# A hybrid diffusion step: the context tile's convolution gate, output product and mixing done beside the expert selection

**Profiler page.** How to read it: one execution, slowest core, us unless ns; L and a number is a source line. 1 busy time by engine, 2 the same in 40 slices (tenths; PEclk the granted TensorE clock), 3 DMA queues, 4 the chain that set the end, 5 groups by cost and what they waited for, 6 DMA issues and landing times.

```text
span 2051.9 us, 32841 instructions
## 1 busy us (share of the span) xinstructions
PE 1979.9 (96%) x12823; PEld 1718.2 (84%) x12823; DVE 1166.4 (57%) x1618; ACT 748.6 (36%) x863; POOL 260.8 (13%) x272
## 2 busy tenths in 40 slices
PE   6999999999999999999999995899999999999995
PEld 4898989899999999999999884677777777777774
DVE  5655546485553232332111557887777777777766
ACT  7622221231111121121111432465556555555555
POOL 1010101010000000000000123111221111112215
PEclk9999999999999999999999997899999999999997
DMA  9011111225553111112332847768888778888888
GB/s 337 22 52 47 42 46 54 102 64 152 151 151 118 42 40 41 41 52 64 90 94 94 303 154 299 295 209 319 317 306 313 271 289 318 318 318 315 307 302 226
DMA packets 180679, 362.85 MB, mean 177 GB/s; under 512 B 11644, under 2 KB 101748, under 8 KB 179732
## 3 DMA queue, kind: packets, MB, share of 16 engines
q1 hardware_dynamic: 161552, 302.34, 40.7%
q0 software_dynamic: 18976, 59.81, 9.8%
q10 hardware_dynamic: 100, 0.03, 0.0%
HBM read 319.11 MB, written 43.03 MB: 176 GB/s over the span
## 4 chain that ended last, share of the span: by engine, by line
PE 86%; issue 4%; DVE 4%; DMA 3%; POOL 1%; ACT 1%; SPq 1%; POOLq 0%; DVEq 0%; ACTq 0%
PE ps L1003 11%; PE ps L1004 11%; PE ps L1005 11%; PE ps L1291 8%; PE ps L1293 8%; PE ps L1300 8%; PE ps L1309 7%; PE ps L1025 3%; PE ps L1026 3%; PE ps L1027 3%; PE ps L1207 2%; PE ps L1208 2%; PE ps L1209 2%; PE ps L1074 1%; PE ps L1075 1%
## 5 line engine op out<-in xcount | busy, mean ns | idle before, releaser
L2363 DVE TENSOR_TENSOR e_lo<-raw,e_hi 128x2048 fp32r<-128x2048 f32 x192 | 439.3, 2290 | 88.1 <-ACT e_hi L1750 88.1
L1750 ACT CAST e_hi<-raw 128x2048 fp32r<-128x2048 f32 x192 | 367.0, 1913 | 208.5 <-PE ps L1300 208.5
L1003 PE MATMUL ps<-h_hi,w_hi 128*128 128x384 f32 x936 | 313.9, 335 | 0.0
L1005 PE MATMUL ps<-h_hi,w_lo 128*128 128x384 f32 x936 | 313.1, 334 | 0.0
L1004 PE MATMUL ps<-h_lo,w_hi 128*128 128x384 f32 x936 | 313.1, 334 | 0.0
L1919 DVE TENSOR_TENSOR w_lo<-w_raw,w_hi 128x1024 fp32r<-128x1024 f32 x64 | 78.1, 1220 | 206.9 <-ACT w_hi L1473 206.0
L1003 PEld LDWEIGHTS ps<-h_hi,w_hi 128*128 128x128 f32 x936 | 175.8, 188 | 3.3 <-issue 3.3
L1004 PEld LDWEIGHTS ps<-h_lo,w_hi 128*128 128x128 f32 x936 | 175.8, 188 | 0.0
L1005 PEld LDWEIGHTS ps<-h_hi,w_lo 128*128 128x128 f32 x936 | 175.8, 188 | 0.0
L1291 PE MATMUL ps<-e_hi,x_hi 128*128 128x512 f32 x512 | 159.7, 393 | 0.2 <-ACT x_hi L1756 0.2
L1293 PE MATMUL ps<-e_lo,x_hi 128*128 128x512 f32 x512 | 157.9, 389 | 0.0
(11 more groups left out here) (315 smaller groups left out, 3311.9 us busy)
## 6 DMA issues: line engine op xcount, KB each, us to landing
raw<-in_w_gate_dram SPq DMA_DIRECT2D x64, 1024.0 KB, 8.0
raw<-in_w_up_dram SPq DMA_DIRECT2D x64, 1024.0 KB, 13.9
raw<-in_w_down_dram SPq DMA_DIRECT2D x64, 1024.0 KB, 10.3
w_raw<-in_w_in_dram SPq DMA_DIRECT2D x48, 512.0 KB, 4.0
ada_k<-in_w_ada_dram SPq DMA_DIRECT2D x32, 512.0 KB, 4.5
merged_d<-merged POOLq DMA_DIRECT2D x16, 576.0 KB, 4.5
ada<-in_w_ada_dram SPq DMA_DIRECT2D x7, 1024.0 KB, 15.3
ret_part<-merged_d POOLq DMA_DIRECT2D x8, 576.0 KB, 4.0
```

Source lines behind the costliest of these rows:

```text
L1003: pe.matmul(out, w_hi[:, slot, k, :], xh, start=(k == 0), stop=False)
L1005: mm = pe.matmul(out, w_lo[:, slot, k, :], xh, start=False, stop=(k == KD - 1))
L1750: act.copy(e_hi[u % 4][:].rearrange("p k n -> p (k n)"), raw[(u + 8) % 12][:].rearrange("p k n -> p (k n)"))\
L2363: dve.tensor_tensor(e_lo[u % 4][:].rearrange("p k n -> p (k n)"), raw[(u + 8) % 12][:].rearrange("p k n -> p (k n)"), e_hi[u % 4][:].rearr ...
```

**Starting point.**

| what | value |
|---|---|
| median of three runs | 2052.39 us |
| profiled execution, its own time | 2053.58 us |
| its span in the profile | 2051.9 us |
| granted TensorE clock, mean | 0.987 |
| PE busy | 1979.9 us, 96% |
| DVE busy | 1166.4 us, 57% |
| ACT busy | 748.6 us, 36% |
| POOL busy | 260.8 us, 13% |
| chain that ended last | PE 86%, issue 4%, DVE 4%, DMA 3% |
| HBM read, written | 319.11 MB, 43.03 MB |

**Computes.**

```python
y_conv = (cb * u) @ w_conv_o
merged = sigmoid(ga) * y_ret + sigmoid(gb) * y_conv      # ga, gb = columns of h @ w_in
m = merged @ w_o
x = x + g1 * rmsnorm(m, n_post_mix)
h = rmsnorm(x, n_pre_ffn) * (1.0 + sc2) + sh2

# expert_choice_ffn(h), for context and latent tokens apart; 16 experts
cap = 2 * t // 16                                        # 16 context rows, 128 latent rows
aff = softmax(hf @ w_router, axis=-1)
vals, idx = top_k(aff.T, cap)
xs = hf[idx]
hid = silu(xs @ w_gate) * (xs @ w_up)
out = hid @ w_down * vals[..., None]
y = zeros_like(hf).at[idx.reshape(-1)].add(out)
```

**Patch.** The sixteen products of the convolution's output stage are made for the 1024 latent columns alone, in two blocks of 512 columns. The context's 128 columns are kept in fp32 (`h_ctx`, `z_ctx`) and multiplied in plain fp32 with unsplit weights in eight units of two blocks (`ctx_block`). These blocks take the place of the context tile's mixing behind the mixing of the last latent tile, and run on into the selection; the context's mixing comes behind them. Its normalisation, turns, routing and selection, and the context products of the first expert, are made within the first expert, the products at its end. The fillers `keep_busy` of the selection are gone. The zeros that the experts' sums start from are written earlier. The core of the diff, in the order SyncE, GpSimd, TensorE, ScalarE, VectorE:

```diff
+CTX_SLOT = [8, 11, 9, 10, 8, 11, 9, 10]
+CTX_UNITS = len(CTX_SLOT)
...
+        h_ctx, z_ctx = at("h_ctx", A_DECAY + SL, [P, KD, P]), at("z_ctx", A_DECAY, [P, KD, P])
+        w_ctx = [at(f"w_ctx{j}", CTX_SLOT[j] * 2 * SL, [P, KD, 2 * P]) for j in range(CTX_UNITS)]
...
+            def load_ctx(j):
+                src = cols2(w, COL_GB * P + 2 * P * j) if j < 4 else cols2(w_conv_o[0], 2 * P * (j - 4))
+                sp.dma_start(w_ctx[j][:], src).then_inc(block_in[j % 4], 16)
...
             sp.wait_ge(wo_lo_done, KD)
-            for u in (0, 3):
-                load_unit(0, u, True)
+            load_ctx(0)
+            load_ctx(1)
...
+            sp.wait_ge(m_made, NT - 2)
+            sp.dma_start(m_ctx[:], merged_d[:, :, 0:P].rearrange("k p n -> p k n")).then_inc(m_in[0], 16)
+            sp.wait_ge(m_made, NT - 1)
+            load_ctx(2)
+            load_ctx(3)
+            sp.wait_ge(projected, ctx_made(0))
+            load_ctx(4)
+            sp.wait_ge(projected, ctx_made(1))
+            load_ctx(5)
+            sp.wait_ge(x1_sq, LAT_TILES)
+            sp.dma_start(flip[:], small_tab[:, N_SMALL:N_SMALL + 2 * P + 3]).then_inc(late_in, 16)
+            sp.wait_ge(projected, ctx_made(2))
+            load_ctx(6)
+            sp.wait_ge(projected, ctx_made(3))
+            load_ctx(7)
+            sp.wait_ge(tabs_ready, 2)
+            sp.dma_start(g2n_d.rearrange("w (k p) -> (w k) p", p=P), g2_row[:]).then_inc(g2_row_moved, 16)
+            sp.wait_ge(projected, ctx_made(4))
+            load_unit(0, 0, True)
+            sp.wait_ge(projected, ctx_made(5))
+            load_unit(0, 3, True)
             sp.wait_ge(m_made, NT)
             load_unit(0, 1, True)
+            sp.dma_start(tabs_c[:], tabs[:, 0:5:2, :]).then_inc(tabs_in[0], 16)
+            sp.dma_start(x_res_c[:], xp).then_inc(xr_in[0], 16)
             load_unit(0, 2, True)
-            for u in range(4, 12):
+            for u in range(4, 8):
                 load_unit(0, u, True)
...
+            sp.wait_ge(parts_made, NT)
+            sp.wait_ge(ctx_scaled, 3)
+            load_unit(0, 8, True)
+            load_unit(0, 9, True)
+            sp.wait_ge(x1_stored[0], 16 * 5)
+            load_unit(0, 10, True)
+            sp.wait_ge(h2_stored[0], 16 * 5)
+            load_unit(0, 11, True)
...
+            pool.tensor_tensor(h_ctx[:], h_hi[:, :, 0:P].bitcast(F32), h_lo[:, :, 0:P].bitcast(F32), ALU.add).then_inc(ctx_kept, 1)
+            pool.wait_ge(mod_row_stored, 64 * KD)
+            pool.memset(zero[:], 0.0).then_inc(zero_ready, 1)
+            pool.wait_ge(zero_ready, 1)
...
+            pool.tensor_tensor(z_ctx[:], z_hi[:, :, 0:P].bitcast(F32), z_lo[:, :, 0:P].bitcast(F32), ALU.add).then_inc(ctx_kept, 1)
...
+            pool.wait_ge(m_in[0], 16 * 5)
+            for half in range(2):
+                ks = slice(4 * half, 4 * half + 4)
+                pool.wait_ge(act_evicted, EA_CONVOUT + KD + 2 + half)
+                pool_steps.did(pool.tensor_tensor(conv_ctx[:, ks, :], conv_ctx[:, ks, :], sig_ctx[:, ks, :], ALU.mult))
+                pool_steps.settle()
+                pool.tensor_tensor(m_ctx[:, ks, :], m_ctx[:, ks, :], conv_ctx[:, ks, :], ALU.add).then_inc(merged_ready, 1)
+            m_deviation(8, 0)
+
+            for b in range(2):
+                pool.wait_ge(h2_stored[b], 16 * 4)
+            pool.wait_ge(sel_read, 1)
+            gather_latents(0)
+
+            pool.wait_ge(tabs_in[0], 16 * 4)
+            pool.wait_ge(ctx_scaled, 1)
+            pool_steps.did(pool.tensor_tensor(x1_c[:], x1_c[:], tabs_c[:, 0, :], ALU.mult))
+            pool.wait_ge(xr_in[0], 16 * 5)
+            pool_steps.settle()
+            pool.tensor_tensor(x1_c[:], x1_c[:], x_res_c[:], ALU.add).then_inc(x1_ready, 1)
+            pool.wait_ge(x1_ready, NT)
+            pool.dma_start(yp, x1_c[:]).then_inc(x1_stored[0], 16)
+            x1_deviation(8, 0)
+            pool.wait_ge(ctx_scaled, 2)
...
+            pool.dma_start(h2_ctx_d, h2_c[:]).then_inc(h2_stored[0], 16)
+            gather_latents(1)
             pool.wait_ge(h2_stored[0], 16 * 5)
-            pool.wait_ge(sel_read, 1)
+            pool.wait_ge(sel_read, 4)
             gather_context(0)
...
+            def project_latents(t, slot, hi, lo):
+
+                pe.wait_ge(w_lo_done, t + 1)
+                for b in range(2):
+                    ts = slice(CTX + HALF * b, CTX + HALF * b + HALF)
+                    for k in range(KD):
+                        out = ps[:, 3 * slot + b, :]
+                        pe.matmul(out, w_hi[:, slot, k, :], hi[:, k, ts], start=(k == 0), stop=False)
+                        pe.matmul(out, w_hi[:, slot, k, :], lo[:, k, ts], start=False, stop=False)
+                        mm = pe.matmul(out, w_lo[:, slot, k, :], hi[:, k, ts], start=False, stop=(k == KD - 1))
+                mm.then_inc(projected, 1)
+
+            def ctx_block(j, f):
+
+                if f == 0:
+                    pe.wait_ge(ctx_kept, 2)
+                    pe.wait_ge(block_in[j % 4], 16 * (j // 4 + 1) + (64 if j % 4 < 3 else 80))
+                held, at_ = (h_ctx if j < 4 else z_ctx), 2 * (j % 4) + f
+                out = ps[:, (0 if j < 4 else 2) + at_ // 4, at_ % 4 * P:(at_ % 4 + 1) * P]
+                for k in range(KD):
+                    mm = pe.matmul(out, w_ctx[j][:, k, f * P:(f + 1) * P], held[:, k, :], start=(k == 0), stop=(k == KD - 1))
+                if f:
+                    mm.then_inc(projected, 1)
...
-                project(T_CONVOUT + 2 * n, 0, h_hi, h_lo)
+                project_latents(T_CONVOUT + 2 * n, 0, h_hi, h_lo)
                 pe.wait_ge(conv_z, KD)
                 pe.wait_ge(dve_evicted, ED_CONVOUT + n)
-                project(T_CONVOUT + 2 * n + 1, 1, z_hi, z_lo)
+                project_latents(T_CONVOUT + 2 * n + 1, 1, z_hi, z_lo)
...
-            mix_and_route(8, 0)
+            pe.wait_ge(x1_ready, 7)
+            ctx_block(0, 0)
+            ctx_block(0, 1)
+            turn_h2(6, 0)
+            ctx_block(1, 0)
+            route_parts(6)
+            ctx_block(1, 1)
+            route(6)
+            ctx_block(2, 0)
+            ctx_block(2, 1)
             turn_h2(7, 1)
+            ctx_block(3, 0)
             route_parts(7)
+            ctx_block(3, 1)
             route(7)
+            pe.wait_ge(x1_ready, 8)
+            ctx_block(4, 0)
             pe.wait_ge(aff_done, NT - 1)
             for t in range(HALF_T):
...
             tr.then_inc(aff_turned, 1)
-            turn_h2(8, 0)
-            route_parts(8)
-            route(8)
-            pe.wait_ge(aff_done, NT)
-            pe.transpose(ps[0:EXPERTS, 3, 0:P], aff[:, 0, 0, :], ident).then_inc(aff_turned, 1)
+            ctx_block(4, 1)
+            for j in range(5, CTX_UNITS):
+                ctx_block(j, 0)
+                ctx_block(j, 1)
+            mix(8, 0, 0)
+            mix(8, 0, 1)
...
+            def first_expert():
+
+                for u in range(4):
+                    if u % 2 == 0:
+                        pe.wait_ge(x_hi_done, u // 2 + 1)
+                    latent(0, u, 0, x_hi, x_lo, x_lo_done)
+                turn_h2_ctx()
+                latent(0, 4, 2, x_hi, x_lo)
+                route_parts(8, h2T_c)
+                latent(0, 5, 2, x_hi, x_lo)
+                route(8)
+                latent(0, 6, 2, x_hi, x_lo)
+                latent(0, 7, 2, x_hi, x_lo)
+                pe.wait_ge(aff_done, NT)
+                pe.transpose(ps[0:EXPERTS, 4, 0:P], aff[:, 0, 0, :], ident).then_inc(aff_turned, 1)
+                for half in range(2):
+                    turn_hidden(half, half + 1)
+                turn_rows(1)
+                down(0, 8)
+                pe.wait_ge(sel_ready, 2)
+                pe.transpose(ps[0:CAP_C, 4, 128:144], sel_v[0:EXPERTS, CAP_L:CAP], id16)
+                pe.transpose(ps[0:CAP_C, 4, 144:160], sel_f[0:EXPERTS, CAP_L:CAP], id16).then_inc(sel_turned, 1)
+                down(0, 9)
+                pe.wait_ge(sel_copied, 2)
+                pe.matmul(ps[:, 7, 0:2 * EXPERTS], flip[0:CAP_C, P:2 * P], sel_c[:], start=True, stop=True).then_inc(sel_flipped, 1)
+                down(0, 10)
+                down(0, 11)
+                pe.wait_ge(sel_read, 6)
+                pe.wait_ge(xc_turned, 1)
+                for u in range(4):
+                    context(u, 4, 0, xc)
+                for u in range(4, 8):
+                    context(u, 7, CAP_Q, xc)
+                pe.wait_ge(hc_turned, 1)
+                for u in range(8, 12):
+                    context(u, 7, 0, hcT)
...
             pe.wait_ge(sel_ready, 1)
-            pe.transpose(ps[0:CAP_C, 3, 128:144], sel_v[0:EXPERTS, CAP_L:CAP], id16)
-            pe.transpose(ps[0:CAP_C, 3, 144:160], sel_f[0:EXPERTS, CAP_L:CAP], id16).then_inc(sel_turned, 1)
-            pe.wait_ge(flip_in, 32)
-            pe.wait_ge(sel_copied, 1)
```

(163 more changed lines are left out.)

187 lines of the change are left out of this document (94 added, 93 removed).

**Outcome.** Change in run time: +0.82%.

The changed kernel took 2069.12 us (median of six runs, 2067.32 to 2070.41) against 2052.43 us before; the ratio is 1.0082, with a 95% interval of 1.0072 to 1.0093. It is slower by 17 us.

The account below looks back on a forecast made before the run. TensorE was taken to bound the kernel (busy 96%, 86% of the chain), VectorE carrying the selection. 2052 - 24.5 - 1 + 1 + 10.6 + 1.5 + 4 = 2043.6, with overlapping stalls 2042 us; range 2031 to 2050.

Parts of the forecast that it names:

- The output stage: Sixteen projections keep only latent columns: units of 10.9 us in place of 12.4, all on the path, about -24.5 us.
- The sum behind it: Terms after the output stage: -1 + 1 + 10.6 + 1.5 + 4 us, with some of the stalls overlapping.
- Mixing and selection: Context's fp32 products replacing tile 8's mixing: -1 us; latent turns in the selection gain only about 2 us.
- the waits behind the indices: Stalls in the first and second experts from late rows and late weights, 2 us each, 4 us in the sum.
- the context's modulated rows arriving late: In the first expert, context rows come late since GpSimd gathers first: 2 us added.
- the second expert's weights: Weights whose slots come free later, at the second expert: 2 us added.
- 10.6 us of context products: First expert's context products come back onto the path: 192 instructions at 7.04 us for 128.
- 1.5 us of turns and routing: Turns and routing of the context tile, in the first expert: +1.5 us.
- Half clock in the first expert: TensorE idles during the gather, so the first expert begins at half clock: +3 us.
- The way to the other side: Late slots starve the second expert, context chain stalls the first: 20 us of waits, 2058 us; slower given 0.06.

Follow-up runs that it names:

- the kernel with free slots: The changed kernel with the first expert's context products reading a constant in place of the weights, so the second expert's units load earlier; 2066.6 us.

**Why the prediction was wrong.**

**The output stage: right.** It was forecast that sixteen products without the context's columns save 24.5 us, all of it on the path. With that stage alone changed, and the context's share left out, the kernel took 2028.0 us, 24.4 less than before.

**The sum behind it: wrong by 25 us.** The rest of the change was forecast at 16 us and cost 2069.1 - 2028.0 = 41 us. The main cause is that the first expert's weights and the context tile's tables were loaded late and all at once: with the context tile's low parts made four rounds earlier and the copy of its tables and its residual rows left out, the kernel took 2055.4 us, 13.7 less, with the same products on TensorE. The steps, by the marks at which the changed kernel falls behind the one with the output stage alone:

**Mixing and selection: 4 us too hopeful.** The forecast was that the context's products in place of the ninth mixing (the context tile's, with `w_o`) win 1 us and that the selection gains 2 more. The products lost 3: the selection began at 1239.1 us, against 1236.0 with the stage alone. TensorE works in order, and three blocks of 1.9 us stand between the turn of the last latent tile and the transposition of its affinities: from 1231.28 to 1238.50 us in the trace. On the other side VectorE lost 5.9 us of context selection; of that the low parts took 1.1, and the mixing of the context, begun at half clock at 1266.2 us, held the turns of the selection to 1279.8 although VectorE had ended at 1277.0. So the selection gained 2.2 us, as forecast, and the latent indices were known at 1281.5 us, 1.0 us later than with the stage alone. That the mixing would start late and half-clocked and take most of the selection's gain was foreseen.

**The step that failed: the waits behind the indices, put at 4 us.** The sum had 2 us for the context's modulated rows arriving late and 2 us for the second expert's weights, put there without a reading of what the loads wait for, and no term at all for the first expert's own weights. In the traces the changed kernel loses 41 us behind the indices. The 10.6 us of context products and 1.5 us of turns and routing that were forecast leave 29 us (an estimate from these numbers), where the forecast had 4 for waits and 3 for half clock. 13.7 us of that are shown by the run named above:

- Up to the first expert's turn of its hidden rows (their transposition, between its gate and up products and its down products) it loses 21.4 us (1333.6 against 1311.2, less the 1.0). In the kernel before, the weight units flowed all through the selection, at 355 GB/s from 1250 to 1280 us. In the changed one the slots hold the context's weights and `w_o`, and the DMA engines moved 1 GB/s in that time. Six units, the copy of the tables and the residual rows were then issued within 9 us, with the latent gather in the same time. VectorE could not overwrite the tables before 1291.2 us, TensorE got its first low operand of the gathered rows at 1302.8 us, and the down weights, which wait for the context's rows, were issued only at 1319.6 us; TensorE stood still, but for one small product, from 1327.9 to 1333.6 us. Each edit alone: low parts four rounds earlier, with all work the same, gave 8.5 us; without the tables' copy, the residual rows, the wait for the copy and the wait of two down units the kernel took 2056.8 us, 12.4 less. With both, the first turn came at 1321.3 us in place of 1333.6.
- From that turn to the next expert's it loses 19.7 us (61.5 against 41.8). Several limits stand side by side: the second expert's weights, whose slots come free at 1351 us; the products, 10.6 us; and two gathers of context rows, one behind the other, with VectorE's low parts behind them (2.7 and 2.8 us in the changed kernel, 5.7 us each once the freed slots keep the DMA engines busy). Freeing the slots gave 2.5 us, cutting the products by 8.6 us gave 0.9 more, and the second gather's own buffer 2.1 more; single steps are at the limit of the noise, but from turn to turn the three took 6.8 us. What the products cost by themselves in the changed kernel was not tried. These three edits and the two above together brought 2050.5 us, and 54.1 us from turn to turn.

What stays open is the rest, 22.5 us between 2050.5 and 2028.0 us. 9.8 of them lie ahead of the first turn (1321.0 against 1311.2) and 12.3 between the turns. The trace of that run shows in the second part TensorE waiting for the turned context rows (2.0 us), for the context's hidden rows (2.2) and for low parts (1.7), and some products and turns after 1321 us at half clock; what of it would go with the context's routing was not tried. In the first part it shows two things that no edit touched. From the indices to the turned latent rows it took 10.2 us (1278.0 to 1288.2), against 6.3 with the stage alone, with TensorE waiting 10.8 us for the gather, which was issued among the loads. And two of VectorE's low parts took 7.24 us, not 4.6, beside GpSimd's work on the context's rows.

**Half clock in the first expert: there, but nearly free.** 3 us were given to it. The granted clock was indeed 0.52 in the mean from 1284 to 1308 us, after some ten us without work. With fillers (products without use that keep the engine busy) it was 0.93 there, and the kernel took 2068.1 us, 1.0 less, which is within the noise: the engine ran faster into the same waits.

**The way to the other side.** A starved second expert and a first one held up by the context chain were named as the strongest way to a slower kernel, with 20 us of waits and 2058 us. That was the right mechanism, too small and with too low a chance: 6% for slower. The list of SyncE's waits in the diff could have raised it. Each load's condition names an event, and the first could be dated from the forecast's own numbers: the context tile's mixing was to end near 1300 us less 24.5, about 1276 us; it ended at 1279.8, and six units and the tables waited for it. The down units waited for the context's routing, which came 40 us later.

**What to carry to other kernels.**

When a transfer shares its buffer with something new, date its release first: read every wait ahead of each load, put a time on the event, and look whether the DMA engines stand still in between. Work moved off a busy engine into a gap is not free if its operands take the slots that the next stage's weights were using during that gap. And where several limits hide each other, removing one can show almost nothing; take them away one after the other, and judge by the stretch between two marks, not by the one edit's time.

**What the runs showed of the hardware.**

VectorE's low part of 128x2048 elements takes 2.29 us, but three of them took 10.91 us, 3.64 each, while GpSimd worked on SBUF rows (start us, us, engine, line, operation, kernel after):

```profile
1291.07 2.34 POOL L921 TENSOR_TENSOR x_c<-x_c,tabs_c 128x1024 f32<-128x1024 f32 x1 [7.40 <-DMA tabs_c<-tabs]
1291.21 10.91 DVE L2531 TENSOR_TENSOR e_lo<-raw,e_hi 128x2048 fp32r<-128x2048 f32 x3 [9.43 <-DMA tabs_c<-tabs]
1293.55 4.22 POOL L924 TENSOR_TENSOR x_c<-x_c,x_res_c 128x1024 f32<-128x1024 f32 x1
```

GpSimd's first operation, which began 0.14 us ahead of VectorE's, took 2.34 us; its second, of the same shape, began while VectorE was at work and took 4.22. VectorE lost 10.91 - 6.87 = 4.04 us. The Trainium skill says in "SBUF — State Buffer", section "SBUF: two separate sides", that a VectorE operation with two SBUF inputs and a GpSimd operation that reads SBUF take one pair of ports as an exclusive lock: the one that starts first has it for its whole instruction and the other waits. The trace agrees: the operation that began first kept its time, and the ones that began later were longer.

A gather is slower while other transfers keep the DMA engines busy. The 128 latent rows landed 4.5 us after their issue in the kernel before, with the DMA engines at a share of 0.34 from 1305 to 1310 us; in the changed kernel, issued among eight loads, they landed after 8.6 us. The quarter rows of the context landed after 2.7 us in the changed kernel, with the DMA engines at a share of 0.14 from 1346 to 1352 us, and after 5.8 us in the kernel with free slots, with a share of 1.03 from 1347 to 1353 us. The Trainium skill says in "DMA: Bandwidth & Descriptors", section "Queues, rings and completion order", that each DMA engine takes turns between the queues that have work, packet by packet; the runs agree, in that the gather gets slower but is not kept until the loads are done: in the changed kernel it landed at 1291.2 us, and the DMA engines went on at a share of 1.02 to 1.03 until 1304 us.

A plain fp32 product of 128x128 by 128 columns costs 0.23 us (in the changed kernel's chain 16 instructions, 1.79 to 1.98 us, for eight products), as much as one of 512 columns on split operands; the 128 of them took 29 us by that.
